# Chunked recurrence of a two-block transformer kernel: products on all four 64x64 quarters of the array, eight banks in the ring, stages fused and reordered

## The diff under test

- The solve is written on the transposed inverse. Its stages are now `ad`, `a2`, `y1`, `a4`, `ya`, `xz`, `l`, `lz`, `z2`; `ya`, `xz` and `lz` each do two products of a head in one stage, and identities are added to operands (`A2I`, `A4I`, `A8I`, `LTI`, `L2I`) instead of adding an earlier matrix to a result. `a8` as a stage of its own, `x3` and `xn` are gone.
- Where before all products went to quarters (0,0) and (1,1) of the array, odd heads now write to the other half of the PSUM partitions, so that (0,1) and (1,0) are used as well, in every solving stage but `l`. `ad` does the transposition of odd heads twice, once for each half.
- The ring of PSUM banks has up to eight banks instead of four (four before `bonus` and after `yk10`, six after `yk00`).
- Order: the first two `sb` stages are issued ahead of the last of eight steps of the projection `v`; the head sums come one step earlier; the scaling of the keys by `k_k` is done by ScalarE from PSUM instead of by VectorE; side work of VectorE (`bonus_*`, `gain_gate`, `gn_*`) hangs on other stages. Weight slots of `o` wait for later stages.

```diff
--- before.py
+++ after.py
 
 def core_stages():
 
...
+    def order(text):
+        return [(w[:-2], int(w[-2]), int(w[-1])) for w in text.split()]
+
+    return order("""
+        kn00 kn10 kn20 kn30 sb00 sb01
+        ad00 ad01 bonus00 a200 a201 sk00 y100 a400 y101 a401 sk01 tok00 ya00 ya01 tok01
+        rv00 xz00 rv01 xz01 l00 yk00 l01 yk01 lz00 lz01 z200 sb10 z201 sb11
+        u00 u01 ad10 ad11 sv00 st00 sv01 st01 a210 sk10 a211 rs10 rs11 y110 a410 sk11 y111 a411
+        u10 u11 y00 y01 ys10 ys11 tok10 ya10 tok11 ya11 sv10 st10 sv11 st11 rv10 xz10 rv11 xz11 y10 y11
+        l10 yk10 l11 yk11 rs20 lz10 rs21 lz11 z210 ys20 z211 ys21
+        sv20 u20 sv21 u21 st20 st21 y20 rs30 rs31 ys30 ys31 u30 u31 y21 y30 y31""")
 
...
-        CORE_SLOT = {"Ad": 0, "A4": 0, "Xn": 0, "AdT": 1, "A4T": 1, "L": 1, "A2": 2, "A8": 2, "LT": 2,
-                     "A2T": 3, "A8I": 3, "L2T": 3, "X": 4, "Z1": 4, "AoT": 5, "Z": 6}
+        CORE_SLOT = {"Ad": 0, "A4": 0, "Xn": 0, "L2I": 0, "AdT": 1, "A4T": 1, "L": 1, "A2": 2, "A8I": 2, "LTI": 2,
+                     "A2T": 3, "Z": 3, "Y": 4, "Z1": 4, "AoT": 5, "A2I": 6, "A4I": 6, "LT": 6}
+
+        def core_at(g):
+            return raw[:, :, :].rearrange("p r c -> p (r c)"), 2048 * ((at["v"] + 2 * g) % RAW)
 
         def core_buf(g, name):
 
-            s = CORE_SLOT[name]
-            return by_head(raw[:, (at["v"] + 2 * g + s // 4) % RAW, 512 * (s % 4):512 * (s % 4) + 512])
+            r, c = core_at(g)
+            return by_head(r[:, c + 512 * CORE_SLOT[name]:c + 512 * CORE_SLOT[name] + 512])
+
+        def core_two(g, names, u):
+
+            r, c = core_at(g)
+            a, b = (CORE_SLOT[n] for n in names)
+            v = r[:, c + 512 * a:c + 512 * a + 1024 * (b - a)].rearrange("p (n r) -> p n r", n=2)[:, :, 0:512]
+            return v.rearrange("p n (j u i) -> p n j u i", u=2, i=HD)[:, :, :, u, :]
+
+        def two(b):
+            return bank(b).rearrange("p (n j i) -> p n j i", n=2, i=HD)
 
...
-        CORE_MM = {"ad": (("AdT", None),), "a2": (("AdT", "Ad"), ("Ad", "AdT")), "x1": (("A2", "X"),),
-                   "a4": (("A2T", "A2"), ("A2", "A2T")), "x2": (("A4", "X"),), "a8": (("A4T", "A4"),),
-                   "x3": (("A8", "X"),), "xn": (("X", "A8I"),), "l": (("Xn", "AoT"), ("AoT", "Xn")),
-                   "l2": (("L", "LT"),), "z1": (("LT", "Z"),), "z2": (("L2T", "Z1"),)}
-        CORE_NEED = {"ad": ["sb"], "a2": ["ad"], "x1": ["a2"], "a4": ["a2"], "x2": ["a4", "x1"], "a8": ["a4"],
-                     "x3": ["a8", "x2"], "xn": ["x2"], "l": ["xn"], "l2": ["l"], "z1": ["l", "x3"],
-                     "z2": ["l2", "z1"], "rv": ["sk"], "yk": ["sk"]}
-        CORE_BANKS = {"sb": 2, "sk": 2, "a2": 2, "a4": 2, "l": 2, "tok": 2, "rs": 2, "y": 0, "ys": 0, "yk": 0, "bonus": 0}
-
-        ring_bank, ring_use, ring_total = {}, {}, [0] * 4
-        turn = 0
+        CORE_MM = {"a2": (("AdT", "Ad"), ("Ad", "AdT")), "y1": (("A2I", "Y"),), "a4": (("A2T", "A2"), ("A2", "A2T")),
+                   "ya": (("A4", "A4T"), ("A4I", "Y")), "xz": (("A8I", "Y"), ("Y", "A8I")),
+                   "l": (("Xn", "AoT"), ("AoT", "Xn")), "lz": (("L", "LT"), ("LTI", "Z")), "z2": (("L2I", "Z1"),)}
+        CORE_NEED = {"y1": ["ad"], "a4": ["a2"], "ya": ["y1", "a4"], "xz": ["ya"], "l": ["xz", "sb"],
+                     "lz": ["l", "xz"], "z2": ["lz"], "rv": ["sk"], "yk": ["sk"]}
+        CORE_TI = {"y1": "a2", "ya": "a4", "lz": "l"}
+        CORE_BANKS = {"rv": 1, "u": 1, "sv": 1, "bonus": 1, "kn": 1, "y": 0, "ys": 0, "yk": 0}
+        ti_stages = [st for st in stages if st[0] in ("a2", "a4", "l")]
+
+        ring_bank, ring_use, ring_total = {}, {}, [0] * 8
+        ring_last = [-8, -7, -6, -5, -12, -11, -10, -9]
         for k, st in enumerate(stages):
             if st[0] == "st":
                 n = stage_no[("sv", st[1], st[2])]
                 ring_bank[k], ring_use[k] = ring_bank[n], ring_use[n]
                 continue
-            ring_bank[k], ring_use[k] = [], []
-            for _ in range(CORE_BANKS.get(st[0], 1)):
-                b = turn % 4
-                turn += 1
+            free = range(8)
+            if k < stage_no[("bonus", 0, 0)] or k > stage_no[("yk", 1, 0)]:
+                free = range(4, 8)
+            elif k > stage_no[("yk", 0, 0)]:
+                free = range(2, 8)
+            ring_bank[k] = sorted(free, key=lambda b: ring_last[b])[0:CORE_BANKS.get(st[0], 2)]
+            ring_use[k] = []
+            for b in ring_bank[k]:
+                ring_last[b] = k
                 ring_total[b] += 1
-                ring_bank[k].append(b)
                 ring_use[k].append(ring_total[b])
 
...
-                            sp.wait_ge(moved[ring_bank[k][0]], ring_use[k][0])
+                            for b, use in zip(ring_bank[k], ring_use[k]):
+                                sp.wait_ge(moved[b], use)
+                        late = (None, ("u", 2, 0), ("st", 2, 0), ("rs", 3, 1))[o - at["v"]]
+                        if late is not None:
+                            sp.wait_ge(core_ps, stage_no[late] + 1)
...
-            def before_v(k):
-                if k == 0:
-                    pe.wait_ge(mixlo_done, 2)
-                    pe.wait_ge(gate_done, 2)
-                if k == 2:
-                    pe.wait_ge(proj_done, 16)
-                    head_sums(k_squares, 4)
-                if k == 3:
-                    pe.wait_ge(krecip_done, 1)
-                    spread(k_norm, 4, core_ps)
-
-            d_gemm(pe, "v", xn_hi, xn_lo, before=before_v)
-
-            pe.wait_ge(ops_done, 1)
-
...
+                elif name == "ad":
+                    pe.wait_ge(adt_done, 2 * i + g + 1)
+                    adt = core_buf(g, "AdT")
+                    for e in range(8):
+                        for h in range(2):
+                            hh = halves[h]
+                            last = mm(o[0][hh, HD * e:HD * e + HD], adt[hh, e, :], ident[hh, hh], True, True)
+                            if e % 2:
+                                c = HD * (e // 2)
+                                last = mm(o[1][halves[1 - h], c:c + HD], adt[hh, e, :], ident[hh, hh], True, True)
                 elif name in CORE_MM:
-                    if name == "xn":
-                        pe.wait_ge(a8i_done, a8_stages.index(("a8", i, g)) + 1)
-                    for e in range(8):
+                    if name == "a2":
+                        pe.wait_ge(moved[ring_bank[stage_no[("ad", i, g)]][0]], ring_use[stage_no[("ad", i, g)]][0])
+                    if name in CORE_TI:
+                        pe.wait_ge(ti_done, ti_stages.index((CORE_TI[name], i, g)) + 1)
+                    for j in range(4):
                         for n, (l, r) in enumerate(CORE_MM[name]):
-                            for hh in halves:
-                                rhs = ident[hh, hh] if r is None else core_buf(g, r)[hh, e, :]
-                                last = mm(o[n][hh, HD * e:HD * e + HD], core_buf(g, l)[hh, e, :], rhs, True, True)
+                            for u in range(2):
+                                for h in range(2):
+                                    e = 2 * j + u
+                                    if name == "l":
+                                        oo = o[n][halves[h], HD * e:HD * e + HD]
+                                    else:
+                                        oo = o[u][halves[h ^ u], 256 * n + HD * j:256 * n + HD * j + HD]
+                                    last = mm(oo, core_buf(g, l)[halves[h], e, :], core_buf(g, r)[halves[h], e, :], True,
+                                              True)
...
+            def before_v(k):
+                if k == 0:
+                    pe.wait_ge(mixlo_done, 2)
+                    pe.wait_ge(gate_done, 2)
+                if k == 1:
+                    pe.wait_ge(proj_done, 16)
+                    head_sums(k_squares, 4)
+                if k == NF - 1:
+                    pe.wait_ge(ops_done, 1)
+                    core(*stages[4])
+                    core(*stages[5])
+                if k == 3:
+                    pe.wait_ge(krecip_done, 1)
+                    spread(k_norm, 4, core_ps)
+
+            d_gemm(pe, "v", xn_hi, xn_lo, before=before_v)
+
+            for st in stages[6:]:
                 core(*st)
...
-                            last = A_(squares[:, 2 * q + t, :], o[:, t, :], ACT.Square,
+                            A_(squares[:, 2 * q + t, :], o[:, t, :], ACT.Square, scale=col(square_cols + 2 * q + t))
+                            last = A_(f3(S(S_H))[:, 2 * q + t, :], o[:, t, :], ACT.Copy,
                                       scale=col(square_cols + 2 * q + t))
...
-            core_act = {"ad": ("Ad",), "a2": ("A2", "A2T"), "a4": ("A4", "A4T"), "a8": ("A8",), "xn": ("Xn",),
-                        "l": ("L", "LT"), "l2": ("L2T",)}
+            core_act = {"a2": ("A2", "A2T"), "a4": ("A4", "A4T"), "xz": ("Xn", "Z")}
```

(154 more changed lines are left out.)

## The program it belongs to

```python
def step(S, inp):                      # 16 heads, S is 64x64 for each head
    r_t, d_t, k_t, v_t, a_t, b_t = inp
    sa = jnp.einsum('bhij,bhj->bhi', S, a_t)
    S = (S * d_t[:, :, None, :] + sa[..., None] * b_t[:, :, None, :]
         + v_t[..., None] * k_t[:, :, None, :])
    return S, jnp.einsum('bhij,bhj->bhi', S, r_t)
_, y = lax.scan(step, state0, (r, decay, k, v, -kk, kk * a))   # 256 steps
...
y = group_norm(y) * gn_g + gn_b + sum(r * k * r_k) * v
h = (y * g) @ w_o
```

## Baseline

| what | value |
|---|---|
| time, median of 3 runs | 1453.14 us (1448.09 to 1455.69) |
| the profiled execution's own time | 1451.1 us |
| its span in the profile | 1449.4 us |
| TensorE busy | 1377.7 us, 95% of the span |
| TensorE weight loads busy | 1246.3 us, 86% |
| VectorE busy | 928.7 us, 64% |
| ScalarE busy | 752.7 us, 52% |
| mean granted TensorE clock | 0.979 of full speed |
| chain of work that ended last | TensorE 88%, VectorE 7%, ScalarE 4% |

### Its profile

One profiled execution on the slowest core, in us unless ns is written; L12 is line 12 of the kernel. 1 busy time (PEld: TensorE's weight loads), 2 busy tenths in 40 slices (PEclk: granted clock), 3 DMA queues, 4 the chain that ended last, 5 costly groups with the idle time before them and its releaser, 6 DMA issues.

```text
span 1449.4 us, 27358 instructions
## 1 busy us (share of the span) xinstructions
PE 1377.7 (95%) x11111; PEld 1246.3 (86%) x11111; DVE 928.7 (64%) x1347; ACT 752.7 (52%) x1159; POOL 47.7 (3%) x89
## 2 busy tenths in 40 slices
PE   7999998899998998999989999999998997999998
PEld 6879897899996887999978998899996886799997
DVE  7986545766677566667775747655555757555555
ACT  5743333655567546555565644544444655444443
POOL 6000000100000000000000000100001000000000
PEclk9999999999998999999999999999999999899999
DMA  9500015755554506555555545556564550355650
GB/s 272 191 7 17 4 42 196 232 190 187 182 182 130 175 1 222 184 192 185 175 174 170 168 162 171 173 178 196 177 189 160 163 185 31 114 177 179 198 174 30
DMA packets 135218, 222.38 MB, mean 153 GB/s; under 512 B 6186, under 2 KB 105746, under 8 KB 134865
## 3 DMA queue, kind: packets, MB, share of 16 engines
q1 hardware_dynamic: 132832, 214.32, 45.5%
q0 software_dynamic: 2144, 6.61, 1.4%
q10 hardware_dynamic: 144, 0.06, 0.0%
HBM read 219.90 MB, written 1.05 MB: 152 GB/s over the span
## 4 chain that ended last, share of the span: by engine, by line
PE 88%; DVE 7%; ACT 4%; issue 1%; DMA 0%; ACTq 0%; DVEq 0%
PE ps L510 85%; PE ps L820 1%; DVE ulo L496 1%; DVE x_sb L1898 1%; DVE scratch L2298 0%; DVE xs L1874 0%; PE ps L1184 0%; DVE xn_lo L1886 0%; DMA scratch<-in_mu 0%; ACT scratch L1412 0%; DVE x_sb L1904 0%; ACT uhi L488 0%; PE ps L1165 0%; PE ps L1334 0%; DVE scratch L1931 0%
## 5 line engine op out<-in xcount | busy, mean ns | idle before, releaser
L496 DVE TENSOR_TENSOR ulo<-raw,uhi 128x1024 fp32r<-128x1024 f32 x398 | 485.9, 1224 | 356.8 <-ACT uhi L488 356.1
L488 ACT ACTIVATE uhi<-raw 128x1024 fp32r<-128x1024 f32 x398 | 420.9, 1059 | 430.1 <-PE ps L510 426.5
L510 PE MATMUL ps<-xn_hi,uhi 128*128 128x256 f32 x1472 | 418.6, 284 | 2.2 <-DVE xn_lo L1886 1.1
L510 PE MATMUL ps<-xn_lo,uhi 128*128 128x256 f32 x1472 | 417.0, 283 | 0.0
L510 PE MATMUL ps<-xn_hi,ulo 128*128 128x256 f32 x1472 | 416.9, 283 | 0.0
L510 PEld LDWEIGHTS ps<-xn_hi,uhi 128*128 128x128 f32 x1472 | 283.1, 192 | 6.1 <-issue 1.9
L510 PEld LDWEIGHTS ps<-xn_lo,uhi 128*128 128x128 f32 x1472 | 283.3, 192 | 1.7
L510 PEld LDWEIGHTS ps<-xn_hi,ulo 128*128 128x128 f32 x1472 | 282.9, 192 | 0.0
L510 PE MATMUL ps<-uhi,xm_hi 128*128 128x512 f32 x512 | 201.4, 393 | 1.8 <-DVE xm_lo L2246 1.1
L510 PE MATMUL ps<-ulo,xm_hi 128*128 128x512 f32 x512 | 200.9, 392 | 0.0
L510 PE MATMUL ps<-uhi,xm_lo 128*128 128x512 f32 x512 | 159.9, 391 | 0.0
(11 more groups left out here) (288 smaller groups left out, 1296.2 us busy)
## 6 DMA issues: line engine op xcount, KB each, us to landing
raw<-in_mlp_w SPq DMA_DIRECT2D x64, 1024.0 KB, 5.3
raw<-in_w_up SPq DMA_DIRECT2D x44, 1024.0 KB, 5.1
raw<-in_w_down SPq DMA_DIRECT2D x22, 1024.0 KB, 4.9
raw<-in_gmlp_w_in SPq DMA_DIRECT2D x16, 1024.0 KB, 5.3
raw<-in_fox_w_in SPq DMA_DIRECT2D x16, 1024.0 KB, 5.2
raw<-in_w_rkv SPq DMA_DIRECT2D x12, 1024.0 KB, 6.4
raw<-in_gmlp_w_out SPq DMA_DIRECT2D x8, 1024.0 KB, 4.9
raw<-in_w_o_rwkv SPq DMA_DIRECT2D x4, 1024.0 KB, 9.6
```

Of the source, the lines that this page charges most:

```text
L488: nc.scalar.activation(ring_unit(uhi, m, n), raw_unit(n, j), ACT.Copy).then_inc(hi_done, 1)
L496: nc.vector.tensor_tensor(ring_unit(ulo, m, n), raw_unit(n, j), ring_unit(uhi, m, n).bitcast(F32), ALU.subtract).then_inc(lo_done, 1)
L510: return nc.tensor.matmul(o, l, r, start=start, stop=stop, skip_group_check=True)
```

## On the chip

About level: a run takes 0.34% less time than it did.

| | before | after |
|---|---|---|
| median | 1450.88 us (1447.71 to 1455.69, 20 runs) | 1445.28 us (1440.35 to 1451.65, 20 runs) |
| ratio | 1 | 0.9966 (95% interval 0.9955 to 0.9976) |
| span of the profiled execution | 1449.4 us | 1443.0 us |

The change gives 0.34%, 4.9 us by the ratio. Forecast were 15 us, and 1438 us inside 1430 to 1450. The median lies inside that range, but so nearly does the median before; of the gain, a third came.

A forecast was written before the change was run, and what follows sets the result against it. TensorE was taken as the limit, not by arithmetic. About 18 us from quarters and 2 from the start, less 1 to 2 for `ad`, 2 to 5 waits, 1 loads: about 15 us less, 1438 us, 1430 to 1450 in 8 of 10 cases.

The forecast's parts named there:

- The pace of the quarters: In the solving stages, four quarters at 64 columns should need some 16 to 20 ns a record, against 30 ns on two.
- The prediction's rival: In the solving stages, weight loads, one per record, keep records at 30 ns whatever the quarter: 1458 us; no separate chance given.
- The prediction's largest term: In the solve, 1536 records fall from 46 us at 30 ns to 25 to 31 us, removing about 18 us.
- The allowance for new waits: In the solve, two groups don't always hide copies and sums behind stages half as long: 2 to 5 us of new waits.
- The start: Issuing `sb` ahead of the last step of `v` covers a VectorE latency and a copy: 2 us gained.
- The held back weights: Later loads of weights for the output projection `o` may cost another 1 us.

## Looking back

### Why the prediction was wrong

**The main cause.** The forecast was 15 us less; measured were 4.9 us less by the ratio 0.9966. The change's largest part puts the products of the triangular solve on all four 64x64 quarters of the array, and their time falls as forecast: 40.6 us of busy time, against 58.4 us with the same changed stages put back on two quarters. But TensorE then runs out of instructions. Ten times in the recurrence it stops, mostly once or twice 125 weight loads and products after the last stop, and goes on 2.3 to 2.8 us after a block of 16.4 KB of instructions has started to arrive. These stops are 9.6 of 10.9 us of idle time for which the profile finds no releaser; on two quarters 0.2 us of the 10.9 were left. TensorE's clock suffers too: over the recurrence 0.92 of full speed was granted, on two quarters 0.98. So 17.8 us of faster solving products ended the recurrence only 4.3 us earlier.

**The pace of the quarters: right.** From stages that used all four quarters, the prediction took 16 to 20 ns a record for 64 columns, against 30 ns on two. Measured in the changed kernel: 192 records in 3.44 us, 18 ns. The Trainium skill, page "TensorEngine Tiling (Array Packing)", section "Key Properties", says that tiles operate independently and can load weights and multiply in parallel; the trace agrees. The prediction's rival, that weight loads hold a record at 30 ns, fell with it. The number of loads and products still has a part in the pace: with half as many for the same columns, these columns took 2.7 us instead of 3.44.

**From pace to time: the step that failed.** The prediction's largest term, about 18 us, took 1536 records at 16 to 20 ns instead of 30 and counted the difference as time of the kernel. It held for the busy time of these products and not for the kernel, since the supply of instructions was the next limit. The term for that was nothing. In the recurrence before, blocks already came with a median distance of 4.2 us (the shortest was 3.3 us), while the array needed 3.75 us for 125 records; at 18 ns it needs 2.2 us. The old profile hid it well, with 3.2 us of idle time without a releaser, yet one stop of 2.38 us in it began as a block started, and the queue's blocks in time would have shown how near the limit was. In the chain from 128 to 176 us, time with no releaser grew from 0.7% to 20.5%. With the same changed stages on two quarters again TensorE is busy 14.5 us longer and idle 10.2 us less up to the end of the recurrence. The kernel took 1452.97 us (ratio 1.0015): the quarters are worth 7.1 us here in place of 18, and part of that is the clock behind the recurrence.

With half of the solve's loads and products for the same columns (every second head's products then have the wrong left operand) stops of this kind were gone but for one of 0.45 us at most, idle time with no releaser was 2.7 us, and the kernel took 1436.33 us, 8.3 us less than the change. Shorter stages and a better clock (0.98) are in these 8.3 us as well, so they are no measure of the stops alone.

The Trainium skill, page "Runtime: NRT & Kernel Launch", section "Instruction fetch mechanics", says that instructions stream through a FIFO in 16 KiB blocks of 256, the next one fetched while the current is executed, and calls the cost of a boundary mostly hidden. The size agrees with the 16.4 KB and the 250 loads and products between stops. The cost was hidden at nearly all boundaries before, but often not at 18 ns a record, where it came to 0.4 to 1.6 us.

**The allowance for new waits: right for what it named.** The prediction had 2 to 5 us of new waits for copies and sums of ScalarE and VectorE. In the waits of TensorE in the recurrence these grew from 2.9 to 6.2 us. Time without a releaser, which grew from 3.2 to 10.9 us, wasn't in the sum at all. Nor was a lower clock: 17.1 us at 1.2 GHz up to the transposes, 10.2 us before, which can cost up to 3.4 us, half of the difference. The sum itself was also rounded up: its terms give 12 to 16 us, not "about 15".

**The start: not contradicted.** The prediction gave 2 us to issuing the first two masked-product stages ahead of the last step of the projection `v`. With them put back behind it the kernel took 1447.1 us, ratio 0.999 against 0.9966: 3.5 us with an interval of about 0 to 7, 1.8 us by medians, and 2.3 us of waits for VectorE came back in the timeline.

**The held back weights: no cost that the runs resolve.** 1 us was set aside for the later loads of the weights of `o`. Without the holding waits the kernel took 1446.71 us, ratio 0.9963: no difference, to within some 3.5 us.

**What stays open.** By the ratios, the change without its quarters is 2 us slower than the kernel before, though it has the better start. Its recurrence isn't slower: its transposes began at 226.67 us, before at 227.36 us. It was 3.0 us behind at the end of `o` (257.26 against 254.26 us), where it ran at a clock of 0.81 and the kernel before at 1.00. Whether the rest of the change (longer `ad` stages, added identities, the other order, the ring) costs a few us beside this, no run took apart. The cause of the low clock is open too: around the end of the recurrence it was at half in all eight profiles, but for 3.4 us in the kernel before and the changed one and for 6.8 to 13.7 us in the others.

### What to carry to other kernels

Before small products are packed so that the array takes them faster, count instructions as well as columns: instructions per microsecond now, and after the change, against the shortest intervals at which the instruction queue has delivered blocks in the trace. Stops with no releaser at equal distances in instructions, a fixed time after a block's start, mean that the stream is the limit; then fewer and larger instructions (more columns for a weight load) can be worth more than faster ones. Here halving the number of solving instructions gave 8.3 us on four quarters and 2.3 us, not clear of noise, on two.

### What the runs showed of the hardware

- A block of instructions (16.4 KB) took 0.9 to 1.4 us on its queue in this stretch, and TensorE went on 2.3 to 2.8 us after its start. Where TensorE had to wait for them, blocks mostly followed each other in 3.7 to 4.2 us, 125 loads and 125 products each: 30 to 34 ns for a load and a product, where the array could do one in 18 ns. The shortest distance in the recurrence before was 3.3 us.
- Products of 64x64 weights with 64 columns in float32 took 30 ns a record on two quarters and 18 ns on four; with 128 columns 56 ns and 28 ns.
- The granted clock was 0.81 of full speed over 30.8 us of the output projection, 11.5 us of it at 1.2 GHz, behind 4.2 us of idle time in 21.5 us; the same work took 4.8 us longer than at 1.00.
- In the middle of the recurrence, from 130 to 205 us, the clock fell to 1.2 GHz only in the three kernels with 9.4 to 11.4 us of idle time without a releaser, for 3.4 to 10.2 us.
